# A hybrid attention layer: third key piece at 384 columns in place of 128, and a root by logarithm, exponential and one Newton step

## The chip, the cores and the metric

The kernel runs on one core of a Trainium2 chip, as one program. The metric is device time in microseconds (us). Five engines work side by side, each with its own queue, and wait for each other on semaphores: TensorE (PE, and PEld for its weight loads), VectorE (DVE), ScalarE (ACT), GpSimd (POOL) and SyncE (SP), which issues most transfers.

## The reference, cut to what matters

One layer with two groups of channels: differential attention, and a short gated convolution. For 2048 latent tokens the keys are the 2048 tokens' own and 128 cached ones, 2176 in all; 128 prompt tokens attend to themselves. Four heads, each with two maps of 64 channels, and values of 128.

```
s = einsum('bqhmd,bkhmd->bhmqk', q, k) * HEAD_DIM ** -0.5
p = softmax(s, axis=-1)
a = p[:, :, 0] - lam * p[:, :, 1]          # difference of the two maps
att = einsum('bhqk,bkhe->bqhe', a, v)
att = rms(att, subln_w) * (1.0 - lam_init) * silu(g_att)
y = x + gate * (concatenate([att, conv], axis=-1) @ w_out)
```

`rms(x, w)` is `x * rsqrt(mean(x*x) + 1e-6) * w`. Everything is float32.

## The kernel before, in words

The program has three stages: projections (to about 830 us), attention (to about 1490), output (to the end). Each engine's queue is written out by hand; there is no scheduler. Semaphores count, and an instruction waits until a count is reached.

**Attention.** The work is cut into 64 blocks: 4 heads x 16 tiles of 128 queries (`n` is the block, `t = n % 4`, `b = t % 2`). Each engine has a function `step(it, t)` with four parts, p = 0 to 3, one for each quarter of a block's scores. The quarters are: first map, first and second piece of the keys; second map, first and second piece. The pieces are the table `PIECES`: 1024, 1024 and 128 columns. A high and a low half of the queries are multiplied separately (`ver`), so every score is the sum of two matmuls.

- PE (L917 to L961): the quarter's scores into two of four banks of PSUM (banks 0 to 3, in turn), then a part of the product with the values (L910, for the block four back), then transposes of the finished map of the block two back (L902). At the end of p = 1 it computes the third piece of both maps into bank 4, 128 columns each (L921). A quarter's scores wait until ScalarE has read the quarter two before (`exp_done`).
- VectorE: the negated maximum of each quarter (L1721) and, once a block, of both third pieces (L1754); at p = 0 a copy of transposed tiles (L1696), then the *product of factors* (L1738, six elements a partition), a sum (L1742) and a reciprocal (L1746), which finish the previous block's softmax; at p = 2 the *combining* (L1703): for the first 1024 columns, `e0 * factor + e1`.
- ScalarE: the exponential of each quarter with its sum (L1293), both third pieces at p = 3 (L1280), the scaling of the second map's first piece (L1267), copies of the transposed tiles (L1242), and the factors (L1311), which the product of factors waits for.
- GpSimd (`factors`, L711): when the reciprocal is there, two tiny products (L715, L717), then on the columns from 1024 on the scaling of both maps (L721, L724, three parts each, table `PARTS`) and their sum in two additions (L730). L715 is its first instruction of a block.

In blocks 6 to 13 VectorE also splits one tile of `w_out` into a high and a low part (L1688).

**Output.** Tokens go in five groups of 448 (the last 384). For a group and a head: squares (L1321), their sum over channels on PE (L994, or L996 and L997), the root on ScalarE (L1332), on VectorE a reciprocal (L1778) and the small work of `norm`: L1780, L1786, a cast (L1789) and the low part (L1796). Then PE multiplies by `w_out`: `mixc` (convolution) and `mixa` (attention) halves (L1017). For the first group, VectorE starts the norms when GpSimd's last addition is done (`a1_ready`, NT), and two heads stand on each side of the last block's copy (L1696).

## Time and profile before

| | |
|---|---|
| median of 3 runs | 1689.78 us (1689.44 to 1689.82) |
| the profiled execution | 1688.27 us |
| its span, first to last instruction | 1686.5 us |
| PE, PEld busy | 1639.2 us (97%), 1448.0 us (86%) |
| VectorE, ScalarE, GpSimd busy | 1047.4 us (62%), 855.9 us (51%), 764.8 us (45%) |
| mean granted clock of PE | 0.993 |

The busy shares are means over three stages. GpSimd, for one, has work in the first quarter of the span and in the attention alone, and there its share is twice the mean. So a change in the attention has to be read from the attention's own rows. Granted clock 1.00 is 2.4 GHz, 0.50 is 1.2 GHz. Matmuls are pipelined: a row's length holds the time that the last of them needs to drain, so what a group costs is read from the chain of waits or from starts.

### The profile page before, as it was taken

Reading aid. Unit: us, or ns where it says so; the run is one execution under the profiler, and the core shown is the slowest. Engines: PE = TensorE matmul, PEld = TensorE weight load, DVE = VectorE, ACT = ScalarE, POOL = GpSimd, SP = SyncE. Lnnn points to the kernel's source line nnn. Section 1 sums busy time; section 2 is a strip of 40 time slices with the busy share of each in tenths; the row PEclk is TensorE's granted clock in tenths of the full one; section 3 lists DMA queues with packets and bytes.
Section 4 is the critical chain, followed back from the end, with each engine's and each line's share of the span. In section 5 each row is a group of like instructions: output and inputs, shape, how many; then the busy total and the mean of one; then the engine's idle time right before and its main releaser. Section 6 shows DMA issues by size and latency. Waiting matters only on the chain.

```text
span 1686.5 us, 25283 instructions
## 1 busy us (share of the span) xinstructions
PE 1639.2 (97%) x8476; PEld 1448.0 (86%) x8476; DVE 1047.4 (62%) x1529; ACT 855.9 (51%) x1788; POOL 764.8 (45%) x807
## 2 busy tenths in 40 slices
PE   4999999999999999999889999999999999999999
PEld 2788999999999999999768788888888888889999
DVE  4553676662344333333489988788788887766662
ACT  4654666640110100001289988888888888722210
POOL 0002898860000000000099999999998999700000
PEclk8999999999999999999999999999999999999999
DMA  9662332342131132113242232114111111254541
GB/s 363 219 210 97 113 111 98 118 147 71 70 106 53 59 106 83 56 40 111 91 98 82 69 79 73 31 36 100 44 36 36 58 38 47 72 208 176 180 156 49
DMA packets 126656, 168.08 MB, mean 100 GB/s; under 512 B 10752, under 2 KB 113152, under 8 KB 125696
## 3 DMA queue, kind: packets, MB, share of 16 engines
q1 hardware_dynamic: 121456, 162.80, 30.0%
q10 hardware_dynamic: 5136, 4.46, 0.8%
q8 instruction: 36, 0.59, 0.1%
q14 instruction: 28, 0.23, 0.0%
HBM read 117.15 MB, written 50.07 MB: 99 GB/s over the span
## 4 chain that ended last, share of the span: by engine, by line
PE 84%; DVE 6%; DMA 3%; ACT 3%; issue 1%; SPq 1%; POOL 1%; ACTq 0%; DVEq 0%; POOLq 0%
PE ps L765 40%; PE ps L921 14%; PE ps L910 12%; PE ps L1017 11%; PE ps L902 6%; DVE stt L1721 2%; DMA scr<-in_xtok 1%; DMA raw<-in_w_in 1%; DMA xt<-in_xtok 1%; DVE e L1703 1%; ACT e L1293 1%; ACT scr L1105 1%; DVE wo L1688 0%; PE ps L817 0%; PE ps L818 0%
## 5 line engine op out<-in xcount | busy, mean ns | idle before, releaser
L765 PE MATMUL ps<-hT,w 128*128 128x448 f32 (+1 forms) x3360 | 677.1, 361 | 0.3 <-DVE w L1404 0.3
L765 PEld LDWEIGHTS ps<-hT,w 128*128 128x128 f32 x3360 | 621.1, 188 | 48.9 <-DVE w L1404 1.1
L1721 DVE TENSOR_REDUCE stt<-ps 128x1 f32<-128x1024 f32 x256 | 312.3, 1220 | 88.7 <-PE ps L921 85.9
L921 PE MATMUL ps<-kb,qb 128*128 (+1 forms) x1280 | 330.1, 388 | 13.5 <-ACT e L1293 8.9
L1293 ACT ACTIVATE e<-ps,stt 128x1024 f32<-128x1024 f32 x256 | 285.8, 1116 | 72.3 <-DVE stt L1721 71.9
L910 PE MATMUL ps<-at,vb 128*128 128x256 f32 x1088 | 275.6, 379 | 0.6 <-ACT atto L1250 0.5
L715 POOL TENSOR_TENSOR stt<-stt,lamc 128x2 f32<-128x2 f32 x64 | 12.5, 195 | 517.6 <-DVE stt L1746 517.6
L921 PEld LDWEIGHTS ps<-kb,qb 128*128 128x128 f32 x1280 | 203.4, 191 | 43.7 <-ACT e L1293 8.6
L910 PEld LDWEIGHTS ps<-at,vb 128*128 128x128 f32 x1088 | 200.4, 189 | 38.1 <-issue 1.1
L721 POOL TENSOR_TENSOR e<-e,stt 128x512 f32<-128x512 f32 (+1 forms) x192 | 207.7, 1082 | 5.0
L724 POOL TENSOR_TENSOR e<-e,stt 128x512 f32<-128x512 f32 (+1 forms) x192 | 180.0, 937 | 0.0
L1212 ACT ACTIVATE scr<-ps 128x448 f32<-128x448 f32 (+1 forms) x40 | 20.9, 532 | 310.9 <-PE ps L765 310.8
L730 POOL TENSOR_TENSOR e<-e 128x512 f32<-128x512 f32 (+1 forms) x128 | 178.4, 1413 | 0.0
L902 PE MATMUL ps<-cst,e 128*128 128x128 f32 x1088 | 170.9, 273 | 1.6 <-ACT at L1242 1.4
L902 PEld LDWEIGHTS ps<-cst,e 128*128 128x128 f32 x1088 | 136.3, 141 | 33.8 <-ACT e L1280 2.3
L1242 ACT ACTIVATE at<-ps 128x512 f32<-128x512 f32 (+1 forms) x256 | 123.8, 511 | 13.2 <-PE ps L902 13.2
L684 POOL TENSOR_TENSOR qx<-qx,scr 128x448 f32<-128x448 f32 (+1 forms) x40 | 45.2, 1129 | 170.4 <-DVE qx L1501 166.4
L1703 DVE SCALAR_TENSOR_TENSOR e<-e,stt 128x1024 f32<-128x1024 f32 x64 | 105.4, 1647 | 4.2 <-ACT e L1267 4.2
L1017 PE MATMUL ps<-mixa,wo 128*128 128x448 f32 (+1 forms) x480 | 103.9, 367 | 3.3 <-DVE mixa L1796 3.2
L765 PE MATMUL ps<-w,hT 128*128 128x512 f32 x408 | 96.8, 396 | 8.6 <-DVE hT L1454 8.5
L1017 PE MATMUL ps<-mixc,wo 128*128 128x448 f32 (+1 forms) x480 | 100.8, 360 | 0.0
L1017 PEld LDWEIGHTS ps<-mixa,wo 128*128 128x128 f32 x480 | 90.8, 193 | 11.0 <-DVE mixa L1796 4.8
(149 smaller groups left out, 1654.4 us busy)
## 6 DMA issues: line engine op xcount, KB each, us to landing
raw<-in_w_in SPq DMA_DIRECT2D x32, 512.0 KB, 4.3
qb<-spill_q SPq DMA_DIRECT2D x256, 64.0 KB, 2.3
scr<-in_xT SPq DMA_DIRECT2D x8, 1024.0 KB, 6.2
raw<-in_w_gate SPq DMA_DIRECT2D x16, 512.0 KB, 4.5
spill_k<-scr SPq DMA_DIRECT2D x32, 224.0 KB, 2.2
spill_q<-scr SPq DMA_DIRECT2D x32, 224.0 KB, 2.2
mixc<-spill_cv SPq DMA_DIRECT2D x8, 896.0 KB, 9.1
xr<-in_xT SPq DMA_DIRECT2D x4, 1792.0 KB, 14.6
```

The lines of the kernel that those rows point to most:

```text
L721: pool.tensor_tensor(e1[:, b, k0:k1], e1[:, b, k0:k1], stt[:, b, 7, 3 + c:4 + c].to_broadcast([P, k1 - k0]), ALU.mult)\
L724: pool.tensor_tensor(e0[:, t, k0:k1], e0[:, t, k0:k1], stt[:, b, 7, c:c + 1].to_broadcast([P, k1 - k0]), ALU.mult)\
L730: add = pool.tensor_tensor(e0[:, t, k0:k1], e0[:, t, k0:k1], e1[:, b, k0:k1], ALU.add)
L765: mm = pe.matmul(out, slot_of(l, j), rhs_of(r, j), start=(i == 0 and j == 0), stop=(i == 2 and j == DJ - 1))
L902: mm = pe.transpose(trbank(g)[:, i * P:(i + 1) * P], e0[:, t, (j0 + i) * P:(j0 + i + 1) * P], ident)
L910: mm = pe.matmul(ps[:, 7, b * 2 * P:(b + 1) * 2 * P], vb[:, js[i]], at[:, b, js[i], :], start=(half == 0 and i == 0), stop=(half == 1 and ...
L921: mm = pe.matmul(out[:, c0 - k0:c1 - k0], qb[:, t, ver, m], keys, start=(ver == 0), stop=(ver == 1))
L1017: mm = pe.matmul(ps[:, k % 4, 0:n], wo[:, o, l, j + H * (1 - half)], part[:, r, j, 0:n], start=(half == 0 and i == 0 and j == 0), stop=(ha ...
L1242: act.activation(at[:, t // 2, j0:j0 + cnt, (t % 2) * P:(t % 2 + 1) * P], trbank(g).rearrange("p (j q) -> p j q", j=cnt), ACT.Copy).then_i ...
L1293: act.activation(dst[:, c * 1024:(c + 1) * 1024], ps[:, 2 * c:2 * c + 2, :].rearrange("p c n -> p (c n)"), ACT.Exp, bias=stt[:, b, 0, 3 * ...
L1703: dve.scalar_tensor_tensor(e0[:, t, k0:k1], e0[:, t, k0:k1], stt[:, t % 2, 7, 0:1], e1[:, t % 2, k0:k1], ALU.mult, ALU.add).then_inc(a_rea ...
L1721: dve.tensor_reduce(stt[:, b, 0, 3 * m + c:3 * m + c + 1], ps[:, 2 * c:2 * c + 2, :].rearrange("p c n -> p (c n)"), AX.X, ALU.max, negate= ...
```

## The change: what it does

- **The pieces.** `PIECES` becomes 1024, 768 and 384 columns, and matmuls are as wide as `WIDE` says: 512, 384, 384. GpSimd's parts become three of 384, and its additions 576 and 576.
- **The third pieces.** Each map's third piece is a step of its own. PE computes the first map's right behind the second quarter, and the second map's at the end of p = 2, both into the same 384 columns of bank 4; the second waits until ScalarE has taken the exponential of the first (`expc_done`). The last transposed tile moves to column 384 of that bank. VectorE takes two maxima of 384 (`max_third`) instead of one over both, ScalarE two exponentials of 384 (`exp_third`), the first before the scaling, the second before the fourth quarter's.
- **ScalarE's copy of the last transposed tile** comes before the first quarter's exponential instead of after it.
- **Start.** The keys up to column 1792 have one semaphore, and only the third piece waits for the rest. ScalarE's table is loaded ahead.
- **The root.** `Sqrt` and VectorE's reciprocal become `Ln`, `Exp` of minus a half, and `Square` on ScalarE, and two products on VectorE (`newton`). For the first group all four heads' products stand before the wait for GpSimd's last addition.
- **Loads.** The second group's attention and gates are loaded before SyncE waits for the end of the attention.

In VectorE's and PE's queues this is what stands there. PE, one block ahead of the loop, from the second product's transposes on: first before, then after the change (`kb`, `qb` are keys and queries, `at`, `vb` the transposed maps and values, `cst`, `e` a transpose).

```order
L921 MATMUL ps<-kb,qb 128x512 x4
L902 MATMUL ps<-cst,e 128x128
L910 MATMUL ps<-at,vb 128x256 x2
L902 MATMUL ps<-cst,e 128x128 x4
L921 MATMUL ps<-kb,qb 128x512 x4
L910 MATMUL ps<-at,vb 128x256 x2
L902 MATMUL ps<-cst,e 128x128 x4
L921 MATMUL ps<-kb,qb 128x128 x4
L921 MATMUL ps<-kb,qb 128x512 x4
L910 MATMUL ps<-at,vb 128x256 x2
L902 MATMUL ps<-cst,e 128x128 x4
L921 MATMUL ps<-kb,qb 128x512 x4
```

And after:

```order
L947 MATMUL ps<-kb,qb 128x512 x4
L927 MATMUL ps<-cst,e 128x128
L935 MATMUL ps<-at,vb 128x256 x2
L927 MATMUL ps<-cst,e 128x128 x4
L947 MATMUL ps<-kb,qb 128x384 x6
L935 MATMUL ps<-at,vb 128x256 x2
L927 MATMUL ps<-cst,e 128x128 x4
L947 MATMUL ps<-kb,qb 128x512 x4
L935 MATMUL ps<-at,vb 128x256 x2
L927 MATMUL ps<-cst,e 128x128 x4
L947 MATMUL ps<-kb,qb 128x384 x6
```

The first piece's matmuls stay; with the second piece's four, now of 384 columns, stand the third's two for the same map, and the four of 128 are gone. Line numbers are those of each kernel's own file: L921 became L947.

VectorE, the last block ahead of the loop, from the first quarter's maximum on (before: L1721 maxima, L1754 the third pieces, L1738 the product of factors, L1703 the combining, L1750 a small reduction):

```order
L1721 TENSOR_REDUCE stt<-ps 128x1
L1696 COPY at<-ps 128x4x128
L1738 TENSOR_TENSOR stt<-stt 128x6
L1742 TENSOR_REDUCE stt<-stt 128x2
L1746 RECIPROCAL stt<-stt 128x2
L1721 TENSOR_REDUCE stt<-ps 128x1 x2
L1754 TENSOR_REDUCE stt<-ps 128x2
L1703 SCALAR_TENSOR_TENSOR e<-e,stt 128x1024
L1721 TENSOR_REDUCE stt<-ps 128x1
L1750 TENSOR_REDUCE stt<-stt 128x2
```

And after:

```order
L1764 TENSOR_REDUCE stt<-ps 128x1
L1731 COPY at<-ps 128x4x128
L1782 TENSOR_TENSOR stt<-stt 128x6
L1786 TENSOR_REDUCE stt<-stt 128x2
L1790 RECIPROCAL stt<-stt 128x2
L1764 TENSOR_REDUCE stt<-ps 128x1
L1750 TENSOR_REDUCE stt<-ps 128x1
L1764 TENSOR_REDUCE stt<-ps 128x1
L1738 SCALAR_TENSOR_TENSOR e<-e,stt 128x1024
L1750 TENSOR_REDUCE stt<-ps 128x1
L1764 TENSOR_REDUCE stt<-ps 128x1
L1794 TENSOR_REDUCE stt<-stt 128x2
```

The maximum of both third pieces, ahead of the combining (now L1738), has become two (L1750): one behind the second quarter's, one behind the combining. L1764 are the quarters' maxima, L1782 is the product of factors.

VectorE behind the loop, where the attention ends and the first output group's norms begin:

```order
L1696 COPY at<-ps 128x4x128
L1738 TENSOR_TENSOR stt<-stt 128x6
L1742 TENSOR_REDUCE stt<-stt 128x2
L1746 RECIPROCAL stt<-stt 128x2
L1703 SCALAR_TENSOR_TENSOR e<-e,stt 128x1024
L1696 COPY at<-ps 128x4x128
L1778 RECIPROCAL csr<-csr 128x448
L1780 SCALAR_TENSOR_TENSOR cy<-atr,sublns,csr 128x448
L1786 TENSOR_TENSOR cy<-cy,gar 128x448
```

And after:

```order
L1738 SCALAR_TENSOR_TENSOR e<-e,stt 128x1024
L1816 SCALAR_TENSOR_TENSOR ps<-ps,cr2a 128x448
L1818 SCALAR_TENSOR_TENSOR csr<-ps,csr 128x448
...
L1731 COPY at<-ps 128x4x128
L1829 SCALAR_TENSOR_TENSOR cy<-atr,sublns,csr 128x448
L1835 TENSOR_TENSOR cy<-cy,gar 128x448
```

L1816 and L1818 are the two products of `newton`, for four heads (three are left out in the rows); L1780 became L1829. They stand ahead of the copy (L1731), and no reciprocal of 448 columns is left.

The diff, cut to its core and moved eight columns to the left; left out are the buffers `cr2a` and `cr2b`, three semaphores, and a sign in a constant (the second product of `newton` gives the negative root):

```diff
@@ -59,8 +59,9 @@
 TGROUPS = [(0, 4), (4, 4), (8, 4), (12, 4), (16, 1)]
-PIECES = [(0, 1024), (1024, SAMPLE), (SAMPLE, KEYS)]
-PARTS = [(1, 1024, 1536), (1, 1536, SAMPLE), (2, SAMPLE, KEYS)]
+PIECES = [(0, 1024), (1024, 1792), (1792, KEYS)]
+WIDE = [512, 384, 384]
+PARTS = [(1, 1024, 1408), (1, 1408, 1792), (2, 1792, KEYS)]
@@ -380,7 +396,13 @@
     cnt = TGROUPS[g][1]
-    return ps[:, 5 + g % 2, 0:cnt * P] if g < 4 else ps[:, 4, 2 * P:(2 + cnt) * P]
+    return ps[:, 5 + g % 2, 0:cnt * P] if g < 4 else ps[:, 4, 3 * P:(3 + cnt) * P]
+def pair(c):
+    k0, k1 = PIECES[c]
+    both = ps[:, 2 * c:2 * c + 2, :].rearrange("p c n -> p (c n)")
+    return both[:, N - WIDE[c]:N - WIDE[c] + k1 - k0]
@@ -563,7 +585,7 @@
                 sp.wait_ge(z_mm, CV0 + CV_UNITS * f + CV * (tg + 1))
-                first_keys(c0, c0 + n, c0, s_k0 if tg < TG - 1 else s_k)
+                first_keys(c0, c0 + n, c0, s_k0)
                 if tg > 0:
@@ -593,7 +615,7 @@
         for i in range(2):
-            sp.wait_ge(att_stored[i], 16 * (ITS - 4 + 1 if tg == 0 else ITS))
+            sp.wait_ge(att_stored[i], 16 * (ITS - 4 + min(4, (c0 + n + 4 * P - 1) // (4 * P))))
         if tg == TG:
@@ -640,6 +662,8 @@
     load_x(0)
+    load_att(1)
+    load_gates(1)
     sp.wait_ge(pv_mm, NT)
@@ -647,8 +671,9 @@
         if tg + 1 < NG:
-            load_att(tg + 1)
-            load_gates(tg + 1)
+            if tg > 0:
+                load_att(tg + 1)
+                load_gates(tg + 1)
             load_mix(tg + 1)
@@ -724,9 +749,9 @@
                 .then_inc(e0_done, 1)
-        for i, (k0, k1) in enumerate(((1024, 1536), (1536, KEYS))):
-            pool.wait_ge(e1_done, 3 * n + 1 + 2 * i)
-            pool.wait_ge(e0_done, 3 * n + 1 + 2 * i)
+        for i, (k0, k1) in enumerate(((1024, 1600), (1600, KEYS))):
+            pool.wait_ge(e1_done, 3 * n + 2 + i)
+            pool.wait_ge(e0_done, 3 * n + 2 + i)
             add = pool.tensor_tensor(e0[:, t, k0:k1], e0[:, t, k0:k1], e1[:, b, k0:k1], ALU.add)
@@ -912,10 +937,11 @@
-    def scores(it, t, out, m, k0, k1):
+    def scores(it, t, out, m, c):
+        k0, k1 = PIECES[c]
         for ver in range(2):
-            for c0 in range(k0, k1, N):
-                c1 = min(c0 + N, k1)
+            for c0 in range(k0, k1, WIDE[c]):
+                c1 = c0 + WIDE[c]
                 keys = kb[:, 0, m, c0:c1] if isinstance(it, int) else \
@@ -928,17 +954,20 @@
                     if isinstance(n, int) and n == 0:
-                        pe.wait_ge(s_k0, 32 * (NG - 2))
+                        pe.wait_ge(s_k0, 32 * (NG - 1))
                     elif t == 0:
-                        pe.wait_ge(s_k, 96 + 64 * (it // 4))
-                if isinstance(n, int) and n == 0 and p == 1:
-                    pe.wait_ge(s_k, 96)
+                        pe.wait_ge(s_k, 64 + 64 * (it // 4))
                 wait(pe, exp_done, 4 * n + p - 1)
-                pair = ps[:, 2 * (p % 2):2 * (p % 2) + 2, :].rearrange("p c n -> p (c n)")
-                scores(it, t, pair, p // 2, *PIECES[p % 2]).then_inc(s_pair, 1)
+                scores(it, t, pair(p % 2), p // 2, p % 2).then_inc(s_pair, 1)
+            if sc and p == 1:
+                if isinstance(n, int) and n == 0:
+                    pe.wait_ge(s_k, 64)
+                wait(pe, expc_done, 2 * n)
+                wait(pe, t_act, 4 * (n - S_TR))
+                scores(it, t, ps[:, 4, 0:WIDE[2]], 0, 2).then_inc(s_ctx, 1)
             if p == 0 and tr_last:
                 if sc or n == NT:
-                    pe.wait_ge(expc_done, n)
+                    pe.wait_ge(expc_done, 2 * n)
                 transposes(n - 1 - S_TR, (t - 1 - S_TR) % 4, 4)
@@ -954,11 +983,9 @@
                 transposes(n - S_TR, (t - S_TR) % 4, p)
-            if sc and p == 1:
-                wait(pe, expc_done, n)
-                wait(pe, t_act, 4 * (n - S_TR))
-                scores(it, t, ps[:, 4, 0:P], 0, SAMPLE, KEYS)
-                scores(it, t, ps[:, 4, P:2 * P], 1, SAMPLE, KEYS).then_inc(s_ctx, 1)
+            if sc and p == 2:
+                pe.wait_ge(expc_done, 2 * n + 1)
+                scores(it, t, ps[:, 4, 0:WIDE[2]], 1, 2).then_inc(s_ctx, 1)
@@ -989,7 +1016,7 @@
             else:
-                pe.wait_ge(c_std, k - 1)
+                pe.wait_ge(c_rs, k - 1)
         if k < H:
@@ -1006,7 +1033,7 @@
             if k < H:
-                pe.wait_ge(c_std, k + 1)
+                pe.wait_ge(c_rs, k + 1)
             else:
@@ -1267,22 +1294,26 @@
+    def exp_third(n, t, m):
+        act.wait_ge(mxc_done, 2 * n + 1 + m)
+        dst = e1[:, t % 2] if m else e0[:, t]
+        act.activation(dst[:, PIECES[2][0]:KEYS], ps[:, 4, 0:WIDE[2]], ACT.Exp,
+                       bias=stt[:, t % 2, 0, 3 * m + 2:3 * m + 3],
+                       accum_out=stt[:, t % 2, 1, 3 * m + 2:3 * m + 3]).then_inc(expc_done, 1)
     def step(it, t, sc=True, tr=True, tr_last=True, out=True, scale=True, after=False):
...
             if sc and p == 3:
-                act.wait_ge(mxc_done, n + 1)
                 wait(act, a1_ready, n - 1)
-                for mc in range(2):
-                    dst = e0[:, t] if mc == 0 else e1[:, b]
-                    em = act.activation(dst[:, SAMPLE:KEYS], ps[:, 4, mc * P:(mc + 1) * P], ACT.Exp,
-                                        bias=stt[:, b, 0, 3 * mc + 2:3 * mc + 3],
-                                        accum_out=stt[:, b, 1, 3 * mc + 2:3 * mc + 3])
-                em.then_inc(expc_done, 1)
+                exp_third(n, t, 1)
             if out and p == 3:
                 att_out(it, t)
+            if p == 0 and tr_last:
+                tr_act(n - 1 - S_TR, (t - 1 - S_TR) % 4, 4)
             if sc:
@@ -1290,14 +1321,13 @@
                 dst = e0[:, t] if m == 0 else e1[:, b]
-                act.activation(dst[:, c * 1024:(c + 1) * 1024],
-                               ps[:, 2 * c:2 * c + 2, :].rearrange("p c n -> p (c n)"), ACT.Exp,
+                act.activation(dst[:, PIECES[c][0]:PIECES[c][1]], pair(c), ACT.Exp,
                                bias=stt[:, b, 0, 3 * m + c:3 * m + c + 1],
                                accum_out=stt[:, b, 1, 3 * m + c:3 * m + c + 1]).then_inc(exp_done, 1)
-            if p == 0 and tr_last:
-                tr_act(n - 1 - S_TR, (t - 1 - S_TR) % 4, 4)
             if out and p == 3:
                 att_store(it, t)
+            if sc and p == 1:
+                exp_third(n, t, 0)
             if scale and p == 1:
@@ -1320,17 +1350,21 @@
         if tg > 0:
-            if k >= H + 2:
-                act.wait_ge(c_sum, k - 1)
+            act.wait_ge(c_half, k - (H - 1 if k < H + 2 else 1))
             act.activation(csh[:, k % 2, 0:n], atr[:, h, 0:n], ACT.Square).then_inc(c_sqh, 1)
...
         k = H * tg + h
+        rs = csr[:, k % 4, 0:n]
         act.wait_ge(c_sum, k + 1)
-        bank = k if tg == 0 else 6 + k % 2
-        act.activation(csr[:, k % 4, 0:n], ps[:, bank, 0:n], ACT.Sqrt, scale=1.0 / P, bias=eps[:])\
-            .then_inc(c_std, 1)
+        act.activation(rs, ps[:, cbank(k), 0:n], ACT.Ln, scale=1.0 / P, bias=eps[:]).then_inc(c_ln, 1)
+        act.wait_ge(c_ln, k + 1)
+        act.activation(rs, rs, ACT.Exp, scale=-0.5).then_inc(c_std, 1)
+        act.wait_ge(c_std, k + 1)
+        if k == 0:
+            act.wait_ge(a1_ready, NT - 1)
+        act.activation(cr2(k)[:, 0:n], rs, ACT.Square, scale=(0.5 / P) ** 0.5).then_inc(c_r2, 1)
@@ -1339,6 +1373,7 @@
+    act.preload_act_table_set("natural_log_exp_and_others")
     act.wait_ge(p_stored, 16)
@@ -1709,18 +1744,27 @@
+    def max_third(n, t, m):
+        dve.wait_ge(s_ctx, 2 * n + 1 + m)
+        dve.tensor_reduce(stt[:, t % 2, 0, 3 * m + 2:3 * m + 3], ps[:, 4, 0:WIDE[2]], AX.X, ALU.max,
+                          negate=True).then_inc(mxc_done, 1)
     def step(it, t, sc=True, den=True, comb=True, tr_last=True):
...
             m, c = p // 2, p % 2
+            if sc and p == 3:
+                max_third(n, t, 1)
             if sc:
...
                     wait(dve, coef_done, n - 1)
-                dve.tensor_reduce(stt[:, b, 0, 3 * m + c:3 * m + c + 1],
-                                  ps[:, 2 * c:2 * c + 2, :].rearrange("p c n -> p (c n)"), AX.X, ALU.max,
+                dve.tensor_reduce(stt[:, b, 0, 3 * m + c:3 * m + c + 1], pair(c), AX.X, ALU.max,
                                   negate=True).then_inc(mx_done, 1)
+            if sc and p == 1:
+                max_third(n, t, 0)
@@ -1745,14 +1789,10 @@
             if p == 3 and sc:
-                dve.wait_ge(mxc_done, n + 1)
+                dve.wait_ge(mxc_done, 2 * n + 2)
                 dve.wait_ge(mx_done, 4 * n + 4)
...
                                   ALU.min).then_inc(gm_done, 1)
-            if sc and p == 2:
-                dve.wait_ge(s_ctx, n + 1)
-                dve.tensor_reduce(stt[:, b, 0, 2:6:3], ps[:, 4, 0:2 * P].rearrange("p (m k) -> p m k", m=2), AX.X,
-                                  ALU.max, negate=True).then_inc(mxc_done, 1)
             if p == 1 and isinstance(n, int) and WO0 < n <= WO0 + DJ:
@@ -1768,14 +1808,23 @@
+    def newton(tg, h):
+        n = GROUPS[tg][1]
+        k = H * tg + h
+        rs, half = csr[:, k % 4, 0:n], ps[:, cbank(k), 0:n]
+        dve.wait_ge(c_r2, k + 1)
+        dve.scalar_tensor_tensor(half, half, P * EPS, cr2(k)[:, 0:n], ALU.add, ALU.mult).then_inc(c_half, 1)
+        dve.wait_ge(c_half, k + 1)
+        dve.scalar_tensor_tensor(rs, half, -1.5, rs, ALU.add, ALU.mult).then_inc(c_rs, 1)
     def norm(tg, h, mine=False):
...
             dve.wait_ge(c_at, 16 * (tg + 1))
-        dve.wait_ge(c_std, k + 1)
-        dve.reciprocal(rs, rs).then_inc(c_rs, 1)
+        if not mine:
+            newton(tg, h)
         dve.wait_ge(c_rs, k + 1)
@@ -1804,6 +1853,8 @@
     step(ITS, 0, sc=False)
+    for h in range(H):
+        newton(0, h)
     step(ITS, 1, sc=False, den=False, comb=False)
...
     dve.wait_ge(t_mm, 5 * (NT - 2))

```

## Rows read from the trace of the kernel before

**Rows 1.** Late attention: busy time by engine (start:end, length, busy of PE, PEld, ...).

```profile
1010.47:1447.00 436.53, 436.53 (x2435) 374.03 (x2433) 354.92 (x496) 388.16 (x881) 400.16 (x452) 1.00 0.18 49
```

**Rows 2.** Chain of waits, late attention: start, length, what.

```profile
1422.48 1.44 PE ps L921 x8
...
1440.62 0.86 PE ps L910 x4
1441.48 0.44 PE ps L902 x4
1441.92 1.37 PE ps L921 x8
...
1444.60 0.92 PE ps L921 x4
```

**Rows 3.** Groups by line and form: count, busy us, mean ns; idle before.

```profile
L765 PE MATMUL ps<-hT,w 128*128 128x384 f32 x672 | 118.6, 334 | 0.0
```

**Rows 4.** Timeline of GpSimd: start, length, instruction [idle before, releaser].

```profile
844.18 0.20 POOL L715 TENSOR_TENSOR stt<-stt,lamc 128x2 f32<-128x2 f32 x1 [479.02 <-DVE stt L1746]
...
1014.16 0.20 POOL L715 TENSOR_TENSOR stt<-stt,lamc 128x2 f32<-128x2 f32 x1 [0.50 <-DVE stt L1746]
...
1198.52 0.20 POOL L715 TENSOR_TENSOR stt<-stt,lamc 128x2 f32<-128x2 f32 x1 [0.50 <-DVE stt L1746]
...
1203.07 1.38 POOL L721 TENSOR_TENSOR e<-e,stt 128x128 f32<-128x128 f32 x1
1204.41 0.40 POOL L724 TENSOR_TENSOR e<-e,stt 128x128 f32<-128x128 f32 x1
1204.77 2.79 POOL L730 TENSOR_TENSOR e<-e 128x512 f32<-128x512 f32 x2
1208.06 0.20 POOL L715 TENSOR_TENSOR stt<-stt,lamc 128x2 f32<-128x2 f32 x1 [0.50 <-DVE stt L1746]
...
1460.10 0.20 POOL L715 TENSOR_TENSOR stt<-stt,lamc 128x2 f32<-128x2 f32 x1 [0.49 <-DVE stt L1746]
```

**Rows 5.** Timeline of GpSimd and VectorE, one early block.

```profile
909.61 2.79 POOL L730 TENSOR_TENSOR e<-e 128x512 f32<-128x512 f32 x2
...
911.12 1.30 DVE L1738 TENSOR_TENSOR stt<-stt 128x6 f32<-128x6 f32 x1
```

**Rows 6.** Timeline of VectorE, one late block.

```profile
1207.37 0.22 DVE L1738 TENSOR_TENSOR stt<-stt 128x6 f32<-128x6 f32 x1
...
1211.77 0.42 DVE L1754 TENSOR_REDUCE stt<-ps 128x2 f32<-128x256 f32 x1
```

**Rows 7.** Timeline of ScalarE, one late block.

```profile
1204.01 0.37 ACT L1280 ACTIVATE e<-ps,stt 128x128 f32<-128x128 f32 x1
...
1205.36 1.12 ACT L1293 ACTIVATE e<-ps,stt 128x1024 f32<-128x1024 f32 x1 [0.27 <-DVE stt L1721]
```

**Rows 8.** Timeline of VectorE, the attention's first block.

```profile
835.95 1.23 DVE L1721 TENSOR_REDUCE stt<-ps 128x1 f32<-128x1024 f32 x1 [1.73 <-PE ps L921]
```

**Rows 9.** Timeline, from the attention to the output.

```profile
1469.13 2.95 DVE L1778 RECIPROCAL csr<-csr 128x448 f32<-128x448 f32 x1 [3.77 <-POOL e L730]
...
1482.36 0.69 DVE L1696 COPY at<-ps 128x512 f32<-128x512 f32 x1 [2.41 <-PE ps L902]
...
1488.30 2.94 DVE L1778 RECIPROCAL csr<-csr 128x448 f32<-128x448 f32 x1
...
1493.76 10.24 PE L1017 MATMUL ps<-mixa,wo 128*128 128x448 f32 x36 [3.25 <-DVE mixa L1796]
```

**Rows 10.** Busy time behind PE's wait; granted clock third from the end.

```profile
1494.00:1497.00 3.00, 3.00 (x9) 2.65 (x10) 0.00 (x0) 0.00 (x0) 0.00 (x0) 0.50 0.60 156
```

**Rows 11.** Chain of waits, output.

```profile
1504.40 7.30 PE ps L1017 x36
```

**Rows 12.** Groups by form, 200 to 360 us, VectorE and ScalarE.

```profile
L1495 DVE SCALAR_TENSOR_TENSOR ps<-ps,scr 128x448 f32<-128x448 f32 x24 | 15.2, 632 | 21.7 <-ACT scr L1156 21.7
...
L1150 ACT ACTIVATE qx<-ps,eps 128x448 f32<-128x448 f32 x24 | 15.0, 623 | 0.0
```

13 lines of the change are left out of this document (12 added, 1 removed).

## The prediction

> **What bounds the kernel now.** I read the busy time by stretch first, to see which engine is full; then the chain of waits, for what one group of scores costs; then GpSimd's timeline, since a gap of one size came back in it; and last the timeline around the two ends of the attention. In the stretch 1010.47 to 1447.00, which holds 45 of the 64 blocks, PE is busy all the time at a granted clock of 1.00 [rows 1]: a block takes 436.53 / 45 = 9.70 us, and PE bounds it. The reader is to see next how near GpSimd is to the same number. Its first instruction of a block (L715) stands at 1198.52 and, a block later, at 1208.06 [rows 4]: 9.54 us, of which 0.50 are idle and 9.04 the rest. VectorE's small product of factors (L1738) shows what the 0.50 are. At 911.12 it lasts 1.30 us [rows 5], where the same six elements need 0.22 at 1207.37 [rows 6]: it came while GpSimd's last addition ran (until 909.61 + 2.79 = 912.40) and was through only at 912.42. After it come one reduction and one reciprocal, and only then may GpSimd begin the next block. So GpSimd and VectorE form a ring of 9.04 + 0.50 = 9.54 us, and PE hides it by 0.16.
>
> The ring's first 17 intervals fit this: 1014.16 - 844.18 = 169.98 us [rows 4] is 9 x 9.54 + 8 x 10.52 within 0.1. The eight are the blocks in which VectorE also splits a tile of `w_out`, which holds GpSimd up for another 0.98 (as the combining L1703 does at 1203.07: 1.38 us for 128 columns, against 0.40 right after) [rows 4]. There the ring bounds the kernel already. The other 46 intervals take 1460.10 - 1014.16 = 445.94 [rows 4], or 9.694 each.
>
> **The change part by part.** *Scores on PE.* A block had 16 matmuls of 512 columns and four of 128; it gets 8 of 512 and 12 of 384: as many, over the same 8,704 columns. Four of 512 take 0.92 us; with four of 128 ahead of them the group takes 1.37 or 1.44 [rows 2], so the narrow four cost 0.45 to 0.52, say 0.48. A matmul of 384 columns takes 118.6 / 672 = 0.176 us in the projections [rows 3]. Before: 4 x 0.92 + 0.48 = 4.16. After: 2 x 0.92 + 12 x 0.176 = 3.95. PE saves 0.21 us a block and would run at 9.49. The lower bound is no gain; the upper 0.29, if the narrow four cost 0.52 and the others shrink with their columns from 0.92 / 4.
>
> The Trainium skill, in "TensorE: Matmul & The Clock Gate", section "Back-to-back issue gap", gives the isolated gap of a matmul as its columns over 2.4 GHz plus 2.5 ns. By that the change buys PE nothing, since neither columns nor count change. The rows disagree: four times 128 columns at the rate of 512 would be 0.23 us, and they show 0.45 to 0.52.
>
> *The other engines' share of a block.* GpSimd: six multiplications over 2,304 columns and two additions over 1,152, before and after; with equal counts and columns I take its 9.04 us as unchanged. ScalarE: six exponentials over the same 4,352 columns, unchanged. VectorE: one maximum of 256 (0.42 us) [rows 6] becomes two of 384, and two of 1024 (1.23) [rows 8] become 768; at (1.23 - 0.42) / 768 = 1.05 ns a column this adds 0.15 us to a block with room for (436.53 - 354.92) / 45 = 1.8 [rows 1]. None of them sets the end by its sum, but the ring stays: with PE at 9.49 it bounds at 9.54. The 46 late intervals fall from 9.694 to 9.54, **46 x 0.154 = 7.1 us**. Bounds: 0, if nothing of PE's saving arrives, and 46 x 0.29 = 13.3, if the ring opens and PE saves its upper bound.
>
> *The first 17 intervals.* Here only the ring counts. It opens when L1738 comes before the last addition starts; then L1738's wait, the reduction and the reciprocal lie beside that addition, and some 0.45 of the 0.50 goes. In the `w_out` blocks L1738 came at 911.12, and the last addition began at 909.61 + 1.25 = 910.86 (the pair's 2.79 us are for 512 and 640 columns) [rows 5]: 0.26 late. The change cuts the additions to 576 and 576, so the last begins 64 columns (0.14 us) later. On VectorE it takes the maximum of 256 from between the second map's first maximum and the combining, shortens two maxima by 0.27 each and sets two of about 0.47 into the queue: 0.13 us less on the way to the combining, and about nothing from there to L1738, since the last exponential is 0.22 shorter as well. 0.26 - 0.14 - 0.13 is just under zero. Against it, ScalarE's new exponential of 384 columns (0.58 us, between 0.37 for 128 and 1.12 for 1024) [rows 7] now stands before the scaling that the combining waits for. Ends: 0 and 17 x 0.45 = 7.7; I take the middle, **4 us**.
>
> *The start.* At 835.95 VectorE had waited 1.73 us for the second pair of scores [rows 8], which PE could not start without the last keys. Now that pair needs no key beyond column 1792, and only the third piece waits; a table load of ScalarE leaves the path too. Ends 0 and 1.7; **1.4 us**, near the upper, because the ring's first mark, 844.18, hangs on VectorE's queue.
>
> *The end.* After the last block VectorE does for each of four heads a reciprocal of 2.95 us, the first only after GpSimd's last addition (1469.13, idle 3.77), and small work, 1493.76 - 1491.24 = 2.5 us for the fourth [rows 9]. PE runs out of work at 1490.51 and waits 3.25 us for it [rows 9]. The granted clock is then 0.50 [rows 10], 1.2 GHz: the next 36 matmuls take 10.24 us [rows 9], where 36 take 7.30 later [rows 11]. The change replaces the reciprocal by two products with one operand in PSUM, such as L1495 in the projections, 0.63 us each while GpSimd was busy too [rows 12], and puts all eight ahead of the wait for GpSimd. ScalarE does three operations of about 0.6 us a head (as L1150) [rows 12] instead of one. Even if these began only at 1469.13, 4 x 1.8 for them, 1.3 for the last head's products, 4 x 2.5 of small work and the copy of 0.69 us between the second and third head [rows 9] end at 1488.3, before PE's 1490.51. So the 3.25 go, and with them the slow clock, 10.24 - 7.30 = 2.94: **6.2 us**. Ends 0 (something else is late there, such as the next group's loads) and 6.2. The rest of the output keeps PE full and gets no cheaper.
>
> Sum: 7.1 + 4 + 1.4 + 6.2 = 18.7. The profiled execution took 1688.27 us (span 1686.5, 1.8 around it), so 1669.6; the median of the runs is 1.5 above that execution, hence **1671 us**.
>
> **Rivals.** *The ring opens everywhere.* If L1738 comes before the last addition in the late blocks too, GpSimd needs some 9.1 and PE bounds at 9.41 to 9.49. For it: 0.26 us decided in the `w_out` blocks. Against: at 1207.37 L1738 came 1.35 us after the last addition began (1204.77 + 1.25 = 1206.02), more than the edits shift. Time: 46 x 0.05 to 0.13 less, 1665 to 1669; with all early blocks open too, 1664 at the middle.
>
> The rule behind the ring is in the Trainium skill, "SBUF — State Buffer", section "Who interferes with whom": a VectorE instruction with two SBUF inputs and a GpSimd instruction that reads SBUF exclude each other, and the later one blocks fully. It speaks against this change, as PE's saving beyond 0.16 us a block would be lost. The 1.30 us at 911.12 agree with it.
>
> *Nothing saved on PE.* If PE's time goes by columns alone it stays at 9.70, and the late term is gone while the others remain: 1671 + 7.1 = 1678. Against it stand the 0.45 to 0.52 of [rows 2]. For it speaks the section "Back-to-back issue gap" of the Trainium skill, cited above.
>
> *The end gains nothing.* If the loads for the next group, or copies queued behind ScalarE's twelve operations, take the place of the fourth head: 1671 + 6.2 = 1677.
>
> *The second third waits (slower).* Both maps' third pieces now use one bank in turn, so PE, before the second map's, waits until ScalarE has read the first map's. From the end of the second pair PE has 0.35 + 0.86 + 0.44 + 0.92 + 0.86 + 0.44 = 3.9 us of other work [rows 2, 3]. That reading needs first the maximum of the pair (0.96 for 768 columns), then the exponential of the pair (0.9, and 0.1 to read its sum), then that of the third (0.58 and 0.2): 2.7; the third's own maximum lies beside the first exponential. That leaves 1.1 us, if VectorE starts the maximum at once. A stall like the 1.30 at 911.12 stands in VectorE's queue right before it and eats that. Behind the wait PE's next scores, products and transposes are queued, and all other engines wait for those. A wait of w costs 64 x (w - 0.21) us against before, with 7.6 for start and end kept; so it decides from 0.33 on, and 0.5 would give 1689.8 + 18.6 - 7.6 = 1701.
>
> **How the numbers follow.** The forecast, ring-bound late and partly open early, has 0.60, and a range of its own from 1666 to 1676. Ring open: 0.15. Nothing saved on PE, or nothing at the end: 0.17. Second third waits: 0.05. The rest, 0.03, is no change: a measurement of this kernel tells about 0.2% (3.4 us) from that. All but the last two are faster by more: faster 0.92, same 0.03, slower 0.05. The range takes in the open ring and the smaller gains: 1663.5 to 1681.
>
> **What would show it.** Late blocks of 9.54 with PE idle about 0.05 in each, L715 idle for 0.50 and the product of factors stretched: the forecast. Late blocks of 9.41 to 9.49 with PE full: the ring open. PE idle before the second map's third piece, released by ScalarE's new exponential: the slower case. Scores of 384 columns at 0.176 us: the PE term. No idle time before PE's first `mixa` matmul and no 0.50 clock behind it: the end. I am wrong if GpSimd's part of a block is not 9.04, or if PE waits in a place that none of these names.

## The result, and the profile after

The changed kernel takes **1671.63 us** (median of 4 runs, 1669.13 to 1672.84), the kernel before beside it 1689.65 (1689.44 to 1689.82). The ratio is 0.9892, 95% interval 0.9874 to 0.9909: 18 us or 1.1% faster. 1671.0 was predicted, with a range of 1663.5 to 1681. Two later measurements, each beside the kernel before on its own chip, gave 0.9899 and 0.9893. The profiled execution took 1672.84 us (span 1671.0), 15.4 less than that of before.

The late attention first, as in [rows 1]: start:end, length, busy of PE, PEld, VectorE, ScalarE, GpSimd, then the granted clock.

```profile
1010.03:1448.65 438.62, 438.02 (x2482) 387.56 (x2481) 367.56 (x551) 392.05 (x899) 408.52 (x460) 1.00 0.18 50
```

These are the 46 late intervals: 438.62 / 46 = 9.535 us, where it was 9.694. PE seems to be busy all the time, as before, and here that misleads. GpSimd's timeline tells it, with the lines that answer to [rows 4]; its first instruction of a block is now L740, the additions L755.

```profile
842.99 0.20 POOL L740 TENSOR_TENSOR stt<-stt,lamc 128x2 f32<-128x2 f32 x1 [477.63 <-DVE stt L1790]
...
900.66 0.20 POOL L740 TENSOR_TENSOR stt<-stt,lamc 128x2 f32<-128x2 f32 x1 [0.50 <-DVE stt L1790]
...
907.89 2.79 POOL L755 TENSOR_TENSOR e<-e 128x576 f32<-128x576 f32 x2
910.63 0.20 POOL L740 TENSOR_TENSOR stt<-stt,lamc 128x2 f32<-128x2 f32 x1
...
1010.03 0.20 POOL L740 TENSOR_TENSOR stt<-stt,lamc 128x2 f32<-128x2 f32 x1 [0.49 <-DVE stt L1790]
...
1207.01 2.79 POOL L755 TENSOR_TENSOR e<-e 128x576 f32<-128x576 f32 x2
1210.30 0.19 POOL L740 TENSOR_TENSOR stt<-stt,lamc 128x2 f32<-128x2 f32 x1 [0.50 <-DVE stt L1790]
...
1448.65 0.20 POOL L740 TENSOR_TENSOR stt<-stt,lamc 128x2 f32<-128x2 f32 x1 [0.50 <-DVE stt L1790]
```

Every late L740 now stands idle for 0.49 to 0.50 us; before, the gaps varied up to 0.88. The ring is what the late blocks wait for. At 910.63 there is no gap: the ring opened in that early block. VectorE's timeline shows why, with the product of factors (L1782), early, then late. The third line is from the output and is taken up there.

```profile
908.96 0.37 DVE L1782 TENSOR_TENSOR stt<-stt 128x6 f32<-128x6 f32 x1
...
1209.29 0.54 DVE L1782 TENSOR_TENSOR stt<-stt 128x6 f32<-128x6 f32 x1
...
1498.61 0.68 DVE L1875 SCALAR_TENSOR_TENSOR yo<-ps,mod,xr 128x448 f32<-128x448 f32 x1 [6.38 <-DMA out_y<-yo]
```

At 908.96 the product came 0.30 us before the last addition (its two took 2.79 from 907.89) and waited for the end of the first. At 1209.29 it came during the last and was through at 1209.83, with that addition's end.

PE's chain in a late block answers to [rows 2]: start, length, what.

```profile
1304.40 1.05 PE ps L947 x6
1305.45 0.86 PE ps L935 x4
1306.32 0.44 PE ps L927 x4
1306.76 0.92 PE ps L947 x4
```

The six score matmuls (L947) are of 384 columns, 1.05 / 6 = 0.175 each; four of 512 stay at 0.92. L935 are the products, L927 the transposes.

The end, PE's timeline, as in [rows 9], and the granted clock of a stretch there:

```profile
1471.08 7.58 PE L935 MATMUL ps<-at,vb 128*128 128x256 f32 x34 [0.51 <-ACT atto L1277]
1478.31 7.65 PE L1044 MATMUL ps<-mixa,wo 128*128 128x448 f32 x36
...
1499.88 0.47 PE L1023 MATMUL ps<-csh,onesr 128*128 128x448 f32 x1 [0.96 <-DVE csl L1808]
```

```profile
1493.00:1500.00 7.00, 6.04 (x31) 5.27 (x30) 1.39 (x3) 2.73 (x5) 0.00 (x0) 1.00 0.83 298
```

The wait of 3.25 us before the first `mixa` matmul is gone, and so is the 0.50 clock of [rows 10]. But PE has a new wait of 0.96 us at 1499.88: VectorE had stood idle for 6.38 us (its row at 1498.61) for the buffer of a result that was still being stored, so `csl`, which PE needs, came late. The chain shows a second loss behind it:

```profile
1478.66 7.31 PE ps L1044 x36
...
1547.26 19.84 PE ps L1044 x96
```

7.31 / 36 = 0.2031 us a matmul before that wait, 19.84 / 96 = 0.2067 behind it, at a clock of 1.00 both times. I call these the two cadences. Between starts of single matmuls they are a pattern of five that averages 202.7 ns, and an even 206.7.

Summed over stretches, against the kernel before: first score (830.30, now 830.49) to GpSimd's first L740 (its mark) 13.88 us became 12.50; the first 17 intervals 169.98 became 167.04; the late 46 went from 445.94 to 438.62; last mark to the first `mixa` matmul 33.66 became 29.66; from there to the end 192.7 stayed 192.7.

### The profile page after: what moved, and what is told of

Its sections match the earlier page's. It is cut to its first block, busy times and chain, and to the rows that moved or that the text cites. A ratio compares the mean times of both kernels' runs of the same rounds, so it can differ in the third digit from the quotient of the medians.

```text
span 1671.0 us, 25614 instructions
## 1 busy us (share of the span) xinstructions
PE 1627.8 (97%) x8476; PEld 1454.4 (87%) x8476; DVE 1016.8 (61%) x1613; ACT 873.3 (52%) x1827; POOL 764.3 (46%) x807
## 4 chain that ended last, share of the span: by engine, by line
PE 87%; DMA 4%; ACT 3%; DVE 3%; issue 1%; SPq 1%; POOL 1%; DVEq 0%; POOLq 0%; ACTq 0%
PE ps L790 40%; PE ps L947 14%; PE ps L935 14%; PE ps L1044 11%; PE ps L927 7%; DMA raw<-in_w_in 1%; DMA scr<-in_xtok 1%; DMA xt<-in_xtok 1%; DVE stt L1764 1%; DMA out_y<-yo 1%; ACT scr L1132 1%; PE ps L842 0%; PE ps L843 0%; ACT e L1324 0%; SPq L419 0%
## 5 line engine op out<-in xcount | busy, mean ns | idle before, releaser
L947 PE MATMUL ps<-kb,qb 128*128 (+2 forms) x1280 | 318.2, 378 | 11.8 <-ACT e L1324 5.2
L1764 DVE TENSOR_REDUCE stt<-ps 128x1 f32<-128x1024 f32 (+1 forms) x256 | 278.0, 1086 | 59.7 <-PE ps L947 59.3
L1324 ACT ACTIVATE e<-ps,stt 128x1024 f32<-128x1024 f32 (+1 forms) x256 | 259.7, 1014 | 75.9 <-DVE stt L1764 69.6
L935 PE MATMUL ps<-at,vb 128*128 128x256 f32 x1088 | 276.6, 380 | 0.7 <-ACT atto L1277 0.5
L740 POOL TENSOR_TENSOR stt<-stt,lamc 128x2 f32<-128x2 f32 x64 | 12.5, 195 | 506.5 <-DVE stt L1790 506.5
L947 PEld LDWEIGHTS ps<-kb,qb 128*128 128x128 f32 x1280 | 215.3, 190 | 30.8 <-issue 6.3
L935 PEld LDWEIGHTS ps<-at,vb 128*128 128x128 f32 x1088 | 198.7, 189 | 29.3 <-ACT atto L1277 3.3
L746 POOL TENSOR_TENSOR e<-e,stt 128x384 f32<-128x384 f32 x192 | 214.4, 1117 | 5.0
L755 POOL TENSOR_TENSOR e<-e 128x576 f32<-128x576 f32 x128 | 178.3, 1412 | 0.0
L749 POOL TENSOR_TENSOR e<-e,stt 128x384 f32<-128x384 f32 x192 | 173.1, 902 | 0.0
L927 PE MATMUL ps<-cst,e 128*128 128x128 f32 x1088 | 171.0, 273 | 2.1 <-ACT e L1301 1.0
L927 PEld LDWEIGHTS ps<-cst,e 128*128 128x128 f32 x1088 | 136.3, 141 | 35.3 <-ACT e L1301 3.1
L1269 ACT ACTIVATE at<-ps 128x512 f32<-128x512 f32 (+1 forms) x256 | 131.6, 515 | 9.4 <-PE ps L927 9.4
L1738 DVE SCALAR_TENSOR_TENSOR e<-e,stt 128x1024 f32<-128x1024 f32 x64 | 89.8, 1404 | 20.8 <-ACT e L1294 20.8
L790 PEld LDWEIGHTS ps<-w,hT 128*128 128x128 f32 x408 | 77.9, 193 | 25.6 <-DVE hT L1489 8.5
```

Source lines behind the costliest of these rows:

```text
L746: pool.tensor_tensor(e1[:, b, k0:k1], e1[:, b, k0:k1], stt[:, b, 7, 3 + c:4 + c].to_broadcast([P, k1 - k0]), ALU.mult)\
L749: pool.tensor_tensor(e0[:, t, k0:k1], e0[:, t, k0:k1], stt[:, b, 7, c:c + 1].to_broadcast([P, k1 - k0]), ALU.mult)\
L755: add = pool.tensor_tensor(e0[:, t, k0:k1], e0[:, t, k0:k1], e1[:, b, k0:k1], ALU.add)
L790: mm = pe.matmul(out, slot_of(l, j), rhs_of(r, j), start=(i == 0 and j == 0), stop=(i == 2 and j == DJ - 1))
L927: mm = pe.transpose(trbank(g)[:, i * P:(i + 1) * P], e0[:, t, (j0 + i) * P:(j0 + i + 1) * P], ident)
L935: mm = pe.matmul(ps[:, 7, b * 2 * P:(b + 1) * 2 * P], vb[:, js[i]], at[:, b, js[i], :], start=(half == 0 and i == 0), stop=(half == 1 and ...
```

## The experiments

They ran in four jobs on four chips; the kernel before was timed beside each (medians 1688.0, 1688.1, 1688.8 and 1689.1). Times are medians of 4 or 5 runs, unless said otherwise.

**The end undone.** The root, the norms, the order of loads and the table load of before, with the new pieces.

```diff
-                    newton(tg, h)
+                dve.reciprocal(rs, rs).then_inc(c_rs, 1)
```

> Edit: the change without its last part; square root and reciprocal, the order of loads and of the norms at the end of the attention are those of the kernel before, the pieces and ScalarE's copy those of the kernel after. It measures the term for the end by itself. Prediction's term: 6.2 us, so 1671.6 + 6.2 = 1677.8. Reading of the two traces: from the last block's first GpSimd instruction to the end the change gained 4.0 us, so 1675.6, with PE idle 3.25 and the 0.50 clock back before the first mixa matmul. Rival (the end gained nothing): 1671.6.

Measured: 1676.70 (1675.59 to 1677.97), against 1671.05 and 1671.13 of the two runs beside it that keep the new end. The term is 5.6 us. PE's timeline has the old wait back, and the granted clock is 0.50 again from 1483 to 1486:

```profile
1483.32 10.17 PE L1041 MATMUL ps<-mixa,wo 128*128 128x448 f32 x36 [3.24 <-DVE mixa L1828]
```

**The first stores earlier.** SyncE holds the first store back until the last attention store has landed and two loads of the next group are issued. Here the first two stores go ahead of both.

```diff
+                    if tg == 0 and o == 2:
+                        sp.wait_ge(pv_mm, NT)
...
+                        load_mix(1)
+                        load_x(1)
                     sp.wait_ge(o_used, DJ * tg + o + 1)
```

> Edit: in SyncE's output loop the first two stores of the first group's result go out ahead of the wait for the last attention store and of the next group's two loads; nothing else. Theory (store): in the changed kernel VectorE stands idle for 6.38 us at 1498.61 for a result buffer, because the first store left only at 1486.31 (the result was there at 1481.81); PE loses 0.96 us at 1499.88 by it, and from there on runs its 448-column matmuls every 206.7 ns in place of 202.7, some 460 of them, 1.84 us. Without the wait PE idle there is 0, the cadence stays at 202.7 through the output, and the time is 2.8 us less than 1672.8, so about 1670.0, with the runs closer together than 1669.1 to 1672.8. Rival (cadence has another cause, such as the place or the traffic): the 0.96 go, 206.7 stays, 1671.8. Rival (the loads of the second group, now later, are late): PE waits near 1517, no gain or slower than 1672.8.

SyncE's timeline, in the changed kernel and here:

```profile
1486.31 3.55 SPq L682 DMA_DIRECT2D out_y<-yo  x3
```

```profile
1482.15 2.79 SPq L684 DMA_DIRECT2D out_y<-yo  x2
```

Measured: 1671.05 (1669.55 to 1671.75). The first store leaves 4.2 us earlier. In its trace VectorE no longer waits for a buffer, PE has no wait in the output, and the chain keeps the fast cadence:

```profile
1478.98 7.29 PE ps L1046 x36
...
1494.37 4.86 PE ps L1046 x24
1499.64 4.86 PE ps L1046 x24
```

From the first `mixa` matmul to the end it took 189.1 us in place of 192.7, 3.6 less in this profile where the theory had 2.8. The median is another matter: the changed kernel itself gave 1671.35 and 1671.36 in later jobs, so the edit is worth nothing that can be told.

**The changed kernel again**, as a base.

> The changed kernel once more, unaltered, beside the other three of this job. It is the base for them. Theory (cadence): from the output's first interruption on, 448-column matmuls follow each other either every 202.7 or every 206.7 ns, and which of the two is drawn anew at each interruption; so the stretch from the first mixa matmul to the end differs between executions by up to 2.6 us, where everything before it agrees within 0.6 us. Rival: the spread of the runs comes from the loads at the start. Time: 1669 to 1673.

Measured: 1671.35 (1670.22 to 1671.93). The late intervals are 9.537, the same. The wait at the fifth result is there too, but the cadences are drawn the other way round: slow from 1479 to 1500, fast behind the wait, to 1608; 191.0 us from the first `mixa` matmul to the end. In the fourth job it ran once more:

> The changed kernel, unaltered, as the base of this job: 1671 to 1672. Its stretch from the first mixa matmul to the end comes out between 189.1 and 192.8, by the cadence that its interruptions draw; the late intervals are 9.54.

Measured: 1671.36 (1669.71 to 1673.95) and 190.7. So it isn't the wait as such that makes the cadence slow. That an interruption draws it anew fits these traces; what decides the draw they don't show.

**The old cut of the additions.**

```diff
-((1024, 1600), (1600, KEYS))
+((1024, 1536), (1536, KEYS))
```

> Edit: the change, but GpSimd's two additions keep the old cut of 512 and 640 columns. Theory of the prediction for the first 17 intervals: the later start of the last addition (0.14 us) decides whether VectorE's six-element product gets in ahead of it; with the old cut it never does, every interval has the idle 0.50 again, the 17 take 169.98 us in place of 167.04, and the time is 1671.6 + 2.9 = 1674.5. Rival (VectorE's shorter way to the combining decides): the openings stay, 1671.6. In both, the late blocks stay at 9.54.

Measured: 1671.13 (1670.78 to 1674.80). The first 17 intervals take 167.76 us, the late ones 9.537. Blocks 7, 9, 11 and 13 still open, with the product 0.17 us ahead of the last addition; only block 1 closed, and it is closed in the repeat of the changed kernel too. My theory falls: the cut decides at most 0.7 us of the 2.9.

**A late cut of the additions.**

```diff
-((1024, 1600), (1600, KEYS))
+((1024, 2048), (2048, KEYS))
```

> Edit: the change, with GpSimd's additions cut 1024 and 128 columns in place of 576 and 576, so that the last one begins about 1.1 us later; same columns, same instructions. Theory (ring): VectorE's product comes 0.75 to 1.05 us after the start of the last addition of 576 and waits for its end; now it comes ahead of the last one, the idle 0.50 of GpSimd's first instruction falls to 0 to 0.3 in most blocks, and PE alone bounds the late ones at 9.41 to 9.49: 46 x 0.05 to 0.13 less, and some of the early 17 too; 1664 to 1669. Rival (the idle time has another cause than the additions): nothing moves, 1671.6. Rival (the product, waiting on the long addition in place of the short one, is no earlier): late blocks 9.54, 1671.6.

Measured: 1669.22 (1666.87 to 1670.54). GpSimd, two blocks, and VectorE's products ahead of them:

```profile
1204.84 2.79 POOL L755 TENSOR_TENSOR e<-e 128x1024 f32<-128x1024 f32 x2
1208.13 0.19 POOL L740 TENSOR_TENSOR stt<-stt,lamc 128x2 f32<-128x2 f32 x1 [0.49 <-DVE stt L1790]
...
1214.56 2.79 POOL L755 TENSOR_TENSOR e<-e 128x1024 f32<-128x1024 f32 x2
1217.42 0.20 POOL L740 TENSOR_TENSOR stt<-stt,lamc 128x2 f32<-128x2 f32 x1
```

```profile
1207.23 0.43 DVE L1782 TENSOR_TENSOR stt<-stt 128x6 f32<-128x6 f32 x1
...
1216.72 0.23 DVE L1782 TENSOR_TENSOR stt<-stt 128x6 f32<-128x6 f32 x1
```

The first product came during the last addition and stretched, and L740 was idle for 0.49; the second came before it, and 0.07 of idle time is left (1217.42 less the additions' end at 1217.35). Late intervals alternate 9.30 and 9.72, 9.508 on average; the early ones without `w_out` are 9.30 or 9.31, but for one of 9.72. The additions are what the product waits for, and the ring was what bounded. The Trainium skill, "SBUF — State Buffer", section "Who interferes with whom", calls the port that VectorE shares with GpSimd an exclusive lock; the stretched products agree: the one at 1207.23 ends at 1207.66, just behind the additions (1207.63).

**PE alone.** GpSimd scales 64 of each 384 columns of the first map and leaves the others unscaled.

```diff
-                    pool.tensor_tensor(e0[:, t, k0:k1], e0[:, t, k0:k1],
+                    pool.tensor_tensor(e0[:, t, k0:k0 + 64], e0[:, t, k0:k0 + 64],
```

> Edit: the change, with GpSimd's three multiplications of the first map cut from 384 to 64 columns each; the rest of those columns stays unscaled. GpSimd then needs some 2 us less in a block and can't bound; what is left is PE's own rate. The prediction's term: 9.49 us a block (bounds 9.41 and 9.70). Reading of the run with additions of 1024 and 128 columns, whose late blocks alternate 9.30 and 9.72: 9.51. Rival (those 9.51 were still the ring): clearly less, 9.41 or below.

Measured (one run): 1666.56, and this stretch of 46 intervals, with GpSimd idle some 2 us in each:

```profile
1007.68:1442.46 434.78, 434.55 (x2477) 386.69 (x2476) 346.38 (x551) 391.85 (x898) 334.66 (x460) 1.00 0.18 49
```

434.78 / 46 = 9.452, but the last of these intervals, behind PE's last scores, is only 8.26 us long. The 40 between these two marks have no such end:

```profile
1045.58 0.20 POOL L740 TENSOR_TENSOR stt<-stt,lamc 128x2 f32<-128x2 f32 x1 [1.82 <-DVE stt L1790]
...
1424.51 0.20 POOL L740 TENSOR_TENSOR stt<-stt,lamc 128x2 f32<-128x2 f32 x1 [1.82 <-DVE stt L1790]
```

(1424.51 - 1045.58) / 40 = 9.473: PE's own rate, 0.02 under the term. The 9.508 before was still partly the ring.

**ScalarE's copy back** behind the first exponential.

```diff
-                    if p == 0 and tr_last:
-                        tr_act(n - 1 - S_TR, (t - 1 - S_TR) % 4, 4)
                     if sc:
                         act.wait_ge(mx_done, 4 * n + p + 1)
...
+                    if p == 0 and tr_last:
+                        tr_act(n - 1 - S_TR, (t - 1 - S_TR) % 4, 4)
```

> Edit: the change, but ScalarE's copy of the last transposed tile stands behind the first exponential again, as in the kernel before. Theory of the prediction: nothing hangs on it late (the ring bounds at 9.54), so within 1 us of the changed kernel. Rival (the copy, 0.25 us, delays the first exponential and by it the factors, so the product of factors comes earlier without it): more of the early 17 intervals open, up to 2 us less. Rival (the bank of the third pieces is free later, PE waits): late blocks longer than 9.54.

Measured: **1721.17** (1720.67 to 1724.12), ratio to before 1.0200 (1.0186 to 1.0213). All three expectations were far off in size; the last named the place. PE's timeline, then ScalarE's, then PE's waits in the late attention (what waited for what: us, times, longest):

```profile
1206.63 0.94 PE L947 MATMUL ps<-kb,qb 128*128 x4
1208.54 0.62 PE L947 MATMUL ps<-kb,qb 128*128 x2 [0.97 <-ACT at L1269]
```

```profile
1206.92 1.12 ACT L1322 ACTIVATE e<-ps,stt 128x1024 f32<-128x1024 f32 x1 [0.85 <-PE ps L927]
1207.94 0.19 ACT L1322 ACTIVATION_READ_ACCUMULATOR e<-ps,stt 128x1 f32 x1
1208.03 0.75 ACT L1269 ACTIVATE at<-ps 128x128 f32<-128x128 f32 x2
```

```profile
PE ps L947 <- ACT at L1269: 35.1, 46, 1.0
```

The first map's third piece shares bank 4 with the last transposed tile and can't be written before ScalarE has copied that tile. The piece now comes right behind the second quarter's scores, so the copy, itself 0.26 us in the changed kernel, has to be out before the exponential of 1.12. Behind it, it stops PE in every block: late intervals of 10.475 in place of 9.535.

**Extra matmuls in the projections.** If an interruption draws the cadence, one can be placed.

```diff
+                if extra:
+                    pe.matmul(ps[:, (CV0 + s) % BANKS, 0:extra], w[:, CV_SLOT[s], 0, 0, :], hT[:, 0, 0, c0:c0 + extra],
+                              start=True, stop=True)
```

> Edit: the change, with one extra matmul of fewer columns (its result is overwritten by the next) ahead of the first 448-column matmul of each convolution filter after the first, where a run of 384-column matmuls ends: 256 columns for the second and third filter, 128 for the fourth, and 64 in the middle of the fourth. Theory (the cadence is drawn by what interrupts the stream): some of the three runs, 480, 480 and 384 matmuls at 206.7 ns in all traces so far, go over to 202.7, each worth 1.9 or 1.5 us; time up to 5 us less. Rival (the place of the operands sets the rate): all stay at 206.7, time the same within 0.5 us.

Measured: 1666.18 (1664.08 to 1668.48), 5.2 us less than the changed kernel beside it. The chain of the second filter, first of the changed kernel, then of this one:

```profile
466.49 117.05 PE ps L790 x583
```

```profile
465.30 118.11 PE ps L790 x600
```

Both hold 480 matmuls of 448 columns; the rest, 103 and 120, have 384 and take 0.1735 us each. That leaves (117.05 - 17.87) / 480 = 206.6 ns and (118.11 - 20.82) / 480 = 202.7. All three filters went over. In no trace of a kernel without the extra matmuls are these runs fast.

**Joined.** Stores, late cut and extra matmuls; and the same with the additions cut 1088 and 64.

> Edit: three edits of the earlier runs joined: the first two stores ahead of the loads, GpSimd's additions cut 1024 and 128, and the extra matmuls of 256, 128 and 64 columns. Theory (the gains lie in different stretches): the extra matmuls were worth 5.2 us (1671.35 to 1666.18), the late cut 1.9 (1671.13 to 1669.22), the stores 0 to 1; sum 1663.5 to 1664.5. Rival (they share a cause, the draw of the cadence): no better than 1666.

> Edit: as the run beside it, but the additions cut 1088 and 64 columns. Theory (ring): with 128 the late blocks alternate 9.30 and 9.72, as GpSimd, 0.15 us a block faster than PE's 9.452, runs into its own next product every other time; with 64 columns in the last addition less lies beside it (about 0.16 us in place of 0.31), so an open block takes about 9.45, as long as PE's, and stays open: late blocks near 9.46 in place of 9.508, 46 x 0.05 = 2.2 us less than beside it, 1661.5 to 1662.5. Rival (the product then comes during the longer addition and pays its whole wait): 9.50 or more, no gain.

Measured: **1662.77** (1662.07 to 1665.67) and 1662.82 (1662.44 to 1665.07), ratios to before 0.9846 (0.9832 to 0.9859) and 0.9850 (0.9835 to 0.9865). The gains add up: 8.6 us under the changed kernel's 1671.35, where the edits alone make 7.1 to 8.1. With 64 columns the late blocks fall to 9.472, near the 9.46 expected, with GpSimd idle for 0.21 to 0.27; over the 40 blocks counted above they take 9.473, the same as with GpSimd's work cut, so the ring is open there and PE alone bounds. The early ones rise to 9.44 from 9.30, since there the ring alone counts, and take back the gain.

```profile
1202.24 2.79 POOL L757 TENSOR_TENSOR e<-e 128x1088 f32<-128x1088 f32 x2
1205.31 0.20 POOL L742 TENSOR_TENSOR stt<-stt,lamc 128x2 f32<-128x2 f32 x1 [0.27 <-DVE stt L1795]
```

**Each cut where it is shorter.**

> Edit: the joined kernel, with the additions cut 1024 and 128 in the first 16 blocks and 1088 and 64 in the other 48. Theory (what bounds differs by stretch): early GpSimd's ring alone bounds, and the cut with 128 was shorter there (166.45 against 168.47 us for the first 17 intervals); late PE bounds, and the cut with 64 was shorter there (435.69 against 437.26). Together 166.5 + 435.7 from the first to the last of the marks, 1.5 to 2 us less than either, about 1661. Rival (a stretch takes back at the change of cuts what the other gained): 1662.8.

Measured: 1663.94 (1663.30 to 1664.53), no better. The attention did as expected, 166.6 and 435.8 us; but its trace has the slow cadence from the first `mixa` matmul (1470.2) to the end, 191.9 us against 189.1 of the kernel with 64 alone. In that execution, the median one, the draw took what the cuts gave; the cadence of the others isn't on record.

## Why the prediction was right, and where it was not

- **Late blocks: 7.1 predicted, 445.94 - 438.62 = 7.3 measured.** The mechanism was as told: gaps of 0.50, stretched products, and PE's saving cut off by the ring. PE alone saves 9.694 - 9.473 = 0.22 a block (0.21 was the term), so the ring kept 9.535 - 9.473 = 0.06 of it from each of 46 blocks. One mark was wrong: PE's idle time in these blocks doesn't show as a gap; the wait hides in the rows of matmuls.
- **First 17 intervals: 4 predicted, 2.4 to 2.9 measured** (three profiles of the changed kernel). The 4 was the middle between two ends, and four or five blocks of the 17 opened. They open in every second `w_out` block: an open one starts GpSimd's next block 0.5 earlier, and then the product comes too late (8.78 us behind 910.63, where the last addition begins 8.57 behind it). The step "0.26 - 0.14 - 0.13 is just under zero" failed. The product went from 0.28 behind the last addition's start to 0.30 ahead of it; 0.14 of that are the cut, as computed, so VectorE's way got 0.44 shorter, not 0.13. What the 0.13 leaves out is the split of a `w_out` tile, which stands on the way to the combining and comes while GpSimd multiplies. Before, then after:

```profile
913.45 1.04 POOL L721 TENSOR_TENSOR e<-e,stt 128x512 f32<-128x512 f32 x1
...
913.86 1.72 DVE L1688 TENSOR_TENSOR wo<-worw,wo 128x1024 fp32r<-128x1024 f32 x1
```

```profile
901.22 0.83 POOL L746 TENSOR_TENSOR e<-e,stt 128x384 f32<-128x384 f32 x1
...
901.81 1.31 DVE L1723 TENSOR_TENSOR wo<-worw,wo 128x1024 fp32r<-128x1024 f32 x1
```

  The split ends 1.09 and 1.07 us behind the multiplication, so in these rows it waits for it. The multiplication is 0.21 shorter and the split begins 0.18 later beside it, so the split's row is 0.41 shorter. With the 0.13 that makes the combining some 0.55 earlier (3.52 us behind GpSimd's first instruction in place of 4.07); 0.11 of it is lost again on the way from there to the product.
- **Start: 1.4 predicted, 1.4 measured** from the first score to the first mark. In both profiles the granted clock is 0.50 for 3.4 us of this stretch (before, then after; the granted clock is third from the end):

```profile
834.02:837.43 3.41, 3.41 (x11) 2.83 (x12) 1.68 (x3) 1.62 (x4) 0.00 (x0) 0.50 0.53 131
```

```profile
837.16:840.57 3.41, 2.94 (x9) 2.27 (x9) 3.27 (x6) 2.07 (x5) 0.00 (x0) 0.50 0.94 365
```

  How long it is 0.50 differs by execution. In one repeat of the changed kernel the clock stays at 1.00, in the other it falls only 1.1 us before the mark, and the stretch is 1.9 shorter than before. In the traces of the old cut, the late cut, the earlier stores, the copy back and the cut with 64 columns, whose start is the same, it is 0.50 for 6.8 us, and the stretch (12.86 to 12.88 us) is only 1.0 shorter. So the 1.4 compares like with like, but the draw alone moves this stretch by 0.9. The table load has no visible part in it: with the end undone it is back, the clock is 0.50 for 6.7 us of the stretch, and that is 12.92.
- **End: 6.2 predicted, 5.6 by the run that undoes it.** The 2.94 for the clock set a row, which holds the time that the last matmul needs to drain, against a piece of the chain; row against row it is 10.24 - 7.65 = 2.6. In the profile shown the end gains 4.0 in all, and that much came ahead of the first `mixa` matmul: the wait of 3.25 and 0.75 more. Behind it gains and losses cancel. The clock gave 2.6. Against the prediction, by which the rest of the output gets no cheaper, three places at which a group's `mixa` matmuls begin gave 0.3 each. Before, the second row below begins 0.19 late (twelve matmuls at 0.2027 from 1527.35 end at 1529.78) and lasts 0.11 longer (VectorE's last `mixa` ahead of it ends only at 1529.91); the changed kernel shows nothing of the kind.

```profile
1527.35 2.59 PE L1017 MATMUL ps<-mixc,wo 128*128 128x448 f32 x12
1529.97 2.70 PE L1017 MATMUL ps<-mixa,wo 128*128 128x448 f32 x12
```

  But 1.2 us were lost at the fifth result (starts 1.32 and 0.31 apart in place of 0.21 each), and some 570 matmuls more than before ran at 206.7 ns (570 x 4 ns = 2.3). "Something else is late there, such as the next group's loads" was the lower bound's reason. It was the first store, queued on SyncE behind a wait and two loads: before, it left at 1499.36, as its result came (1499.33); now the result is there at 1481.81 and the store leaves at 1486.31. In the profile of the run with earlier stores, which loses neither, the end gains 4.0 + 3.6 = 7.6, more than the upper bound of 6.2. That a cadence exists the prediction did not know, though before's chain has it: 4.96 for 24 matmuls at its end, 4.86 earlier in the output.
- **Nothing saved on PE** is out by 9.473 and by the 0.175 of a matmul of 384. **The ring opens everywhere** did not happen, but a cut of the additions makes it happen. (Its time with all early blocks open is 1663 by its own terms, 1667 - 3.7, not 1664.)
- **Left out: the copy.** The rival that is slower looked at the second third's wait and gave ScalarE's move of the copy no price. Without that move the first third's wait costs 50 us, and the change would have been slower than before. Here the forecast was right by an edit that it did not weigh.
- **The sum.** That 1671.0 lies 0.6 from the median is in part luck. Between the two profiles the terms make 15.4, not 18.7; the profile of before lay 1.4 under the median of its runs, that of after 1.2 above. What an execution draws in cadence and clock is as large as the smaller terms.

## What to carry to other kernels

Where two engines wait for each other once a block, a saving on the engine that looks full is worth only the distance to that ring: look for a gap of constant size on the engine that is not full, and for a tiny instruction that is stretched, and place the instruction that blocks it so that it begins later. When a step that writes a shared bank moves forward, price every reader of that bank, also one that takes a quarter of a microsecond. Before 1 to 3 us in a matmul-bound stretch are put down to an edit, compare the spacing of the matmuls themselves.

## What the hardware showed that I had not expected

PE has two steady spacings for pairs of a weight load and a matmul of 448 columns, 202.7 and 206.7 ns, both at a granted clock of 1.00. A stream keeps one for 600 matmuls and more. It changed at waits, at matmuls of other widths and, in one trace, at a semaphore behind which a weight load came some 55 ns late; the same wait led to the slow one in one execution and to the fast one in the next. What chooses is open. It moves this kernel by up to 8 us: three runs of 480, 480 and 384 matmuls in the projections, about 5 us, and some 700 in the output.
